# Interleaved feature tiles and paired loads in a split-precision encoder layer

## The chip, the cores and the metric

The kernel runs on 8 cores of one Trainium2 chip. The cores exchange nothing: each computes 64 of the 256 tokens for one half of the 4,096 output columns. The metric is the device time of the slowest core, in microseconds.

## The reference

One layer (DEPTH is 1) of an encoder: RMSNorm, attention with a gate path, and a gated add of a projected side input. Cut to what matters here:

```python
h = rms_norm(x, norm_g)                       # x: 256 x 4096
u = h @ attn_w_in                             # 4096 x (4096 q + 1024 k + 1024 v + 4096 z)
q, k, v, z = split(u)
q, k = rms_norm(q, q_g), rms_norm(k, k_g)     # per head of 128
s = q @ k.T * scale - slopes * |t - s|        # masked where |t - s| > 128, and a sink logit
o = softmax([s, sink])[..., :-1] @ v
x = x + (o * silu(z)) @ attn_w_out            # 4096 x 4096
gate = sigmoid(rms_norm(x, ple_g) @ ple_w_gate)   # 4096 x 4096
out = x + (p @ ple_w_proj) * gate             # p: 256 x 256
```

## The kernel before

All products are done in two parts: a 32-bit operand is split into a high part, rounded to the matmul's type, and a remainder. Each tile of weights goes through the same steps, and such a tile is called a unit (`UNITS`, 456 of them):

1. SP issues its load from HBM into the ring `raw_w` (128 partitions x `RAW_COLS` = 11,264 columns of 4 bytes), line 327. Before that it waits, at line 326, until VectorE has split the last unit whose place the load takes (`RAW_AFTER`).
2. ScalarE rounds it into `w_hi` (line 420), once the load's semaphore has come.
3. VectorE subtracts: `w_lo` = `raw_w` - `w_hi` (line 587), and counts `lo_done`. With that the place in `raw_w` is free.
4. TensorE multiplies with both (lines 770 and 771, or 780 to 782 for keys and values) and counts `unit_done`, which frees the places in `w_hi` and `w_lo` (a ring of 5,120 columns).

The order of the units is fixed by `make_units`. First come four input phases of 8 query heads and 2 key heads each. A phase takes 32 feature tiles (of 128 features) in turn, and for each an A unit (keys, values and four query heads, 1,024 columns, 512 KB) and a B unit (four query heads and the gate path z, 1,536 columns, 768 KB). Then the output stage has 128 units of 1,024 columns for `w_out`; between them the new x (x1) is built. The last stage has the units of `w_gate` and `w_proj`. The places in the ring are given out one unit after another by `ring`; a unit that doesn't fit before the end starts at column 0. Eight to eleven units fit.

In phase 0 the tokens are loaded too: ahead of each A unit SP loads a tile of the transposed x, 128 features x 256 tokens (128 KB, line 324), into one of eight slots (`x_st`), after ScalarE, VectorE and GpSimd have used its earlier content. ScalarE scales it by the norm's weights `g1` and rounds it (`token_hi`, line 424), VectorE makes the remainder (lines 591 and 593), GpSimd keeps the own tokens and adds up the squares (lines 348 to 355).

The attention of a phase runs while the units of the next phase (or of the output stage) come: its small instructions are put behind units at fixed places, by tables of offsets. At the start of a phase VectorE and ScalarE empty the accumulators: `kvs` (lines 615 and 436), the query sums `qs` (619) and the gate sums `zs` (624).

A tile of features is the same 128 consecutive features in x, in the weights and in `g1`. `add_x` (line 793) adds the own x to the output sums by products with the identity.

Of the kernel before, what the change touches and what calls it, by code (L numbers as in the profile page):

```python
# [39 lines left out]
KT = D_MODEL // P  # L40
# [11 lines left out]


RAW_COLS, W_COLS = 11264, 5120
X_RING = 8
ATT_A, ATT_B = 6, 7
PROJ_AT = 20
LAST_SMALL = 8
# [14 lines left out]
STORE_AFTER = 24  # L73
# [45 lines left out]
UNITS, FIRST = make_units()  # L119


def ring(cols):

    at, after, held, start = [], [], [], 0
    for u, unit in enumerate(UNITS):
        if start + unit.cols > cols:
            start = 0
        end = start + unit.cols
        under = [v for v in held if at[v] < end and start < at[v] + UNITS[v].cols]
        at.append(start)  # L130
        after.append(max([v + 1 for v in under] + after[-1:], default=0))
        held = [v for v in held if v not in under] + [u]
        start = end
    return at, after


RAW_AT, RAW_AFTER = ring(RAW_COLS)
W_AT, W_AFTER = ring(W_COLS)
RAW_SEMS = max(u - after for u, after in enumerate(RAW_AFTER)) + 1


PIECES = {0: [(0, 0, N, 0), (1, 0, N, N)], 1: [(2, 0, N, 2 * N)],
# [3 lines left out]
def encoder_layer(nc, xT, w_a, w_b, w_out, w_gate, w_proj, pT, g1T, g2T, q_gT, k_gT, sink, key_pos, own_pos, out):  # L146
    ctx = ExitStack()
    with ctx:
        def sb(name, shape, dt=F32):
            return ctx.enter_context(nc.sbuf_tensor(name, shape, dt))  # L150

        def sem(name):
            return ctx.enter_context(nc.semaphore(name))
# [41 lines left out]
        oT, go = kvs[:, 0, :], kvs[:, 1, :]  # L195
        z_low = S[0:OWN, :, :].rearrange("q j s -> q (j s)").rearrange("q (h j d) -> q h j d", h=2, d=HEAD_DIM)

        def x_st(kt):

            slot = kt % X_RING  # L200
            return S[:, slot, :] if slot < 4 else kvs[:, (slot - 4) // 2, (slot % 2) * SEQ:(slot % 2 + 1) * SEQ]

        dist = sb("dist", [P, SEQ])
        ident, ones = sb("ident", [P, P]), sb("ones", [P, 1])
        g1, g2 = sb("g1", [P, KT]), sb("g2", [P, KT])
        qg, kg = sb("qg", [P, 1]), sb("kg", [P, 1])
        slopes, nsink = sb("slopes", [P, PHASES * PAIRS]), sb("nsink", [P, PHASES * PAIRS])
        pos = sb("pos", [P, 1])
# [15 lines left out]
        x_in = [sem(f"x_in{k}") for k in range(X_RING)]  # L224
        x_hi, x_lo, x_squared, x_kept = sem("x_hi"), sem("x_lo"), sem("x_squared"), sem("x_kept")
        own_squares, sums_ps, ms_ready, r_ready = sem("own_squares"), sem("sums_ps"), sem("ms_ready"), sem("r_ready")
        g1_in, vec_in, pos_in, p_in = sem("g1_in"), sem("vec_in"), sem("pos_in"), sem("p_in")
# [23 lines left out]
        def raw(u):  # L251
            return raw_w[:, RAW_AT[u]:RAW_AT[u] + UNITS[u].cols]
# [10 lines left out]
        TOP, BOTTOM = slice(0, OWN), slice(OWN, P)  # L263
# [29 lines left out]

        @block.sync
        def _(sp):
            def source(unit):
                if unit.kind == "a":
                    return w_a[unit.part, unit.kt]
                if unit.kind == "b":
                    return w_b[unit.part, unit.kt]  # L300
                if unit.kind == "out":
                    return w_out[unit.part, unit.kt, unit.sub]
                if unit.kind == "proj":
                    return w_proj[unit.sub, unit.kt]
                if unit.part == 0:
                    return w_gate[unit.kt]
                block_of = w_gate[KT + (unit.part - 1) * KT // 2 + unit.kt // 2]
                return block_of[:, unit.kt % 2 * N:unit.kt % 2 * N + unit.cols]

            def store(piece):  # L310
                n = PIECE_NO[piece]
                _, lo, hi, col = piece
# [3 lines left out]
            for u, unit in enumerate(UNITS):  # L316
                if unit.kind == "a" and unit.part == 0:
                    kt = unit.kt
                    if kt >= X_RING:

                        sp.wait_ge(x_lo, kt - X_RING + 1)
                        sp.wait_ge(x_squared, kt - X_RING + 1)
                        sp.wait_ge(x_kept, kt - X_RING + 1)
                    sp.dma_start(x_st(kt), xT[kt]).then_inc(x_in[kt % X_RING], 16)
                if RAW_AFTER[u] > 0:
                    sp.wait_ge(lo_done, RAW_AFTER[u])
                sp.dma_start(raw(u), source(unit)).then_inc(raw_in[u % RAW_SEMS], 16)
                if u == FIRST["gate", 1] + STORE_AFTER:
# [8 lines left out]
        def _(pool):  # L337
# [27 lines left out]
            for p in range(PHASES):  # L365
# [12 lines left out]
                for j in range(PAIRS):  # L378
                    last = pool.tensor_scalar(S[:, j, :], dist[:, :], slopes[:, p * PAIRS + j:p * PAIRS + j + 1], None, ALU.mult)
# [34 lines left out]
        @block.scalar  # L414
        def _(act):
            def hi(u):
                act.wait_ge(raw_in[u % RAW_SEMS], 16 * (u // RAW_SEMS + 1))
                if W_AFTER[u] > 0:
                    act.wait_ge(unit_done, W_AFTER[u])
                nc.scalar.activation(split(w_hi, u), raw(u), ACT.Copy).then_inc(hi_done, 1)  # L420

            def token_hi(kt):
                act.wait_ge(x_in[kt % X_RING], 16 * (kt // X_RING + 1))
# [160 lines left out]
        def _(dve):  # L584
# [140 lines left out]
            dve.wait_ge(g1_in, 16)  # L725
# [41 lines left out]
        def _(pe):  # L767
# [19 lines left out]
            def add_x(part, sub):  # L787

                pe.wait_ge(x_kept, KT)
                pe.wait_ge(consts, 3)  # L790
                for b in range(2 * sub, 2 * sub + 2):
                    for k in range(N // P):
                        nc.tensor.matmul(ps[TOP, 4 * part + b, k * P:(k + 1) * P], xo[:, 16 * part + 4 * b + k, :], ident[:, :],
                                         start=False, stop=False)

            def products(u, unit):
# [117 lines left out]
            def x1_transposes(c):  # L914
# [96 lines left out]
```

## Time and profile before

| what | value |
|---|---|
| median of 3 runs | 856.86 us (852.98 to 858.04) |
| the profiled execution | 858.62 us |
| its span on the slowest core (7) | 856.8 us; all cores 849.7 to 856.8 us |
| busy: TensorE, VectorE, ScalarE, GpSimd | 728.9, 715.5, 610.8, 246.8 us |
| DMA | 276.07 MB, mean 322 GB/s over the span |

The page shows one execution on its slowest core. A view by stage shows for each stretch the busy time of each engine with its number of instructions, the clock granted to TensorE as a share of full speed, the share of time that the 16 DMA engines were busy, and what they moved. Phase 0 lies at 0 to 155 us, phases 1 to 3 from there to 525 us, the output stage up to about 725 us, the gate stage behind it.

### The profile page before, as it was taken

How to read it: one execution, taken by the hardware profiler on the slowest of the kernel's cores; microseconds unless marked ns; L12 is line 12 of the kernel's file. 1: busy time of each engine (PE TensorE's matmuls, PEld its weight loads, DVE VectorE, ACT ScalarE, POOL GpSimd, SP SyncE). 2: the span in 40 equal slices, each digit the busy share in tenths (PEclk: the TensorE clock that was granted, in tenths of full speed). 3: DMA queues.
4: the chain of work that ended last, by engine and by line, in shares of the span. 5: the costliest groups of instructions: out<-in, count | busy, mean ns of one | idle time of the engine just before them, and what ended most of it. 6: DMA issues, size and time to landing. Idle time of an engine off the chain costs nothing.

```text
span 856.8 us, 8530 instructions; the slowest of 8 cores (849.7 to 856.8 us)
## 1 busy us (share of the span) xinstructions
PE 728.9 (85%) x2886; PEld 521.1 (61%) x2886; DVE 715.5 (84%) x686; ACT 610.8 (71%) x693; POOL 246.8 (29%) x189
## 2 busy tenths in 40 slices
PE   4877887899999899999899999887787787777687
PEld 3555555688777688777687777565464454444354
DVE  5989999978888878887978878979778788888786
ACT  4666667776776867776866776877866687767665
POOL 3656777154041064041072041062300000000310
PEclk9999999988899888899988899999999999999989
DMA  8999999999999999999999999999999999999993
GB/s 267 321 304 315 327 321 336 330 339 332 333 327 340 332 333 326 339 341 315 342 338 326 341 318 337 335 330 334 297 337 331 320 346 319 338 313 341 317 325 125
DMA packets 71868, 276.07 MB, mean 322 GB/s; under 512 B 8784, under 2 KB 13264, under 8 KB 71824
## 3 DMA queue, kind: packets, MB, share of 16 engines
q1 hardware_dynamic: 70672, 275.28, 97.4%
q10 hardware_dynamic: 1152, 0.24, 0.3%
q8 instruction: 23, 0.38, 0.2%
q14 instruction: 21, 0.17, 0.1%
HBM read 274.97 MB, written 0.52 MB: 322 GB/s over the span
## 4 chain that ended last, share of the span: by engine, by line
DMA 60%; DVE 24%; ACT 9%; PE 4%; issue 2%; SPq 0%; ACTq 0%; DVEq 0%
DMA raw_w<-in_w_b 38%; DVE w_lo L587 20%; DMA raw_w<-in_w_out 15%; ACT w_hi L420 8%; DMA raw_w<-in_w_gate 7%; PE ps L770 1%; PE ps L771 1%; DVE aT L591 1%; DVE qs L619 1%; PE ps L855 1%; PE ps L857 1%; PE ps L856 1%; DVE zs L624 0%; DVE over_aT L693 0%; DVE aT L593 0%
## 5 line engine op out<-in xcount | busy, mean ns | idle before, releaser
L587 DVE TENSOR_TENSOR w_lo<-raw_w,w_hi 128x1024 fp32r<-128x1024 f32 (+1 forms) x456 | 630.7, 1408 | 128.2 <-ACT w_hi L420 126.9
L420 ACT ACTIVATE w_hi<-raw_w 128x1024 fp32r<-128x1024 f32 (+1 forms) x456 | 529.0, 1170 | 230.3 <-DMA raw_w<-in_w_b 122.6
L770 PE MATMUL ps<-w_hi,aT 128*128 128x512 f32 x608 | 261.0, 429 | 37.7 <-DVE w_lo L587 30.4
L771 PE MATMUL ps<-w_lo,aT 128*128 128x512 f32 x608 | 250.0, 411 | 0.0
L770 PEld LDWEIGHTS ps<-w_hi,aT 128*128 128x128 f32 x608 | 122.1, 201 | 100.7 <-DVE w_lo L587 69.8
L770 PE MATMUL ps<-w_hi,goS 128*128 128x512 f32 x256 | 113.4, 443 | 42.8 <-DVE w_lo L587 40.0
L780 PE MATMUL ps<-w_hi,aT 128*128 128x512 f32 x256 | 109.6, 428 | 37.3 <-DVE w_lo L587 33.9
L771 PEld LDWEIGHTS ps<-w_lo,aT 128*128 128x128 f32 x608 | 122.4, 201 | 22.2
L782 PE MATMUL ps<-w_hi,aT 128*128 128x512 f32 x256 | 104.3, 407 | 0.0
L781 PE MATMUL ps<-w_lo,aT 128*128 128x512 f32 x256 | 104.1, 406 | 0.0
L770 PEld LDWEIGHTS ps<-w_hi,goS 128*128 128x128 f32 x256 | 48.9, 191 | 90.6 <-DVE w_lo L587 80.1
L771 PE MATMUL ps<-w_lo,goS 128*128 128x512 f32 x256 | 102.5, 401 | 0.0
L780 PEld LDWEIGHTS ps<-w_hi,aT 128*128 128x128 f32 x256 | 50.9, 199 | 66.0 <-issue 43.6
L782 PEld LDWEIGHTS ps<-w_hi,aT 128*128 128x128 f32 x256 | 50.8, 198 | 11.1
L781 PEld LDWEIGHTS ps<-w_lo,aT 128*128 128x128 f32 x256 | 51.2, 200 | 8.5
L771 PEld LDWEIGHTS ps<-w_lo,goS 128*128 128x128 f32 x256 | 49.4, 193 | 6.8
L355 POOL TENSOR_TENSOR over_P<-over_P 128x256 f32<-128x256 f32 x31 | 49.4, 1593 | 2.4
L390 POOL TENSOR_TENSOR zs<-zs,qs 128x512 f32<-128x512 f32 x4 | 5.2, 1298 | 147.3 <-ACT qs L483 147.3
L367 POOL TENSOR_TENSOR rstd<-ss,mhalf 128x8 f32<-128x8 f32 x4 | 6.6, 1662 | 113.7 <-DVE ss L642 113.7
L401 POOL TENSOR_TENSOR p_raw<-p_raw,mhalf 64x1 f32<-64x1 f32 x1 | 1.5, 1490 | 116.3 <-DVE p_raw L711 116.3
L398 POOL TENSOR_TENSOR goS<-kvs,goS 128x512 fp32r<-128x512 f32 x4 | 8.9, 2230 | 80.2 <-ACT goS L490 80.2
L394 POOL TENSOR_SCALAR zs<-zs,rinv 128x128 f32<-128x128 f32 x16 | 30.3, 1909 | 0.4
(128 smaller groups left out, 509.9 us busy)
## 6 DMA issues: line engine op xcount, KB each, us to landing
raw_w<-in_w_b SPq DMA_DIRECT2D x128, 768.0 KB, 12.5
raw_w<-in_w_a SPq DMA_DIRECT2D x128, 512.0 KB, 12.7
raw_w<-in_w_out SPq DMA_DIRECT2D x128, 512.0 KB, 14.7
raw_w<-in_w_gate SPq DMA_DIRECT2D x60, 512.0 KB, 15.2
S<-in_xT SPq DMA_DIRECT2D x16, 128.0 KB, 14.5
kvs<-in_xT SPq DMA_DIRECT2D x16, 128.0 KB, 14.1
raw_w<-in_w_proj SPq DMA_DIRECT2D x4, 512.0 KB, 15.0
raw_w<-in_w_gate SPq DMA_DIRECT2D x8, 256.0 KB, 12.9
```

What stands on the lines that cost most here:

```text
L355: pool.tensor_tensor(sq_sum, sq_sum, x_sq[:, kt % 2, :], ALU.add).then_inc(own_squares, 1)
L394: last = pool.tensor_scalar(zs[:, j, :], zs[:, j, :], rinv[:, j:j + 1], None, ALU.mult)
L398: pool.tensor_tensor(goS[:, p * HEADS:(p + 1) * HEADS, 1, :], go.rearrange("q (h t) -> q h t", t=OWN), goS[:, p * HEADS:(p + 1) * HEADS, 0 ...
L420: nc.scalar.activation(split(w_hi, u), raw(u), ACT.Copy).then_inc(hi_done, 1)
L587: nc.vector.tensor_tensor(split(w_lo, u), raw(u), split(w_hi, u).bitcast(F32), ALU.subtract).then_inc(lo_done, 1)
L591: nc.vector.scalar_tensor_tensor(aT_rest[:, kt, :], x_st(kt), g1[:, kt:kt + 1], aT_top[:, kt, :].bitcast(F32), ALU.mult, ALU.subtract)
L619: last = nc.vector.tensor_tensor(qs[hh * OWN:(hh + 1) * OWN], low_heads(2, hh, TOP), q_low[:, hh], ALU.add)
L770: nc.tensor.matmul(ps[:, bank, :], stationary, split(w_hi, u, col, N), start=first, stop=False)
L771: return nc.tensor.matmul(ps[:, bank, :], stationary, split(w_lo, u, col, N), start=False, stop=last)
L780: nc.tensor.matmul(ps[:, t, :], top, whi, start=kt == 0, stop=False)
L781: nc.tensor.matmul(ps[:, t, :], top, wlo, start=False, stop=False)
L782: nc.tensor.matmul(ps[:, t, :], rest, whi, start=False, stop=kt == KT - 1)
```

## The change

The features are dealt to tiles in another way. A block of four tiles holds 512 consecutive features, and tile i of a block takes feature 4q + i for partition q. So the rows of four tiles that belong to one partition lie next to each other in HBM, and a load can take several tiles with one long row for each partition. Nothing in the inputs' layout changes.

- The tokens come in blocks of four tiles, one load of 512 KB with rows of 4 KB, into one of two block buffers (the same memory as the eight slots). The first four tiles are still loaded one by one, with rows of 1 KB.
- In the input phases the A units of two neighbouring feature tiles come in one load of 1 MB (rows of 8 KB), and so do the two B units (1.5 MB, rows of 12 KB). The first four feature tiles of phase 0 are loaded one by one.
- In the output stage two units come in one load of 1 MB: in part 0 the two halves of a feature tile, in part 1 the units of two neighbouring tiles. These are two rows of 4 KB for each partition, 512 KB or 1 MB apart in HBM.
- `ring` gives out places by loads, and a place is free when the last unit of the earlier load has been split. The order in which units are rounded, split and multiplied is the same, and so is the ring's size. There are 268 loads of weights instead of 456.
- `g1` comes in the old order and is sorted on the chip: four small matmuls with the identity and four copies on VectorE, ahead of everything else. `add_x` writes its sums to every fourth column.

```diff
+X_BLOCK = 4
+PAIR_ALL = True
+def make_loads():
...
+        together = [u]
+        if unit.kind in "ab" and unit.kt % 2 == 0 and (unit.part or unit.kt >= X_BLOCK):
+            together.append(u + 2)
+        elif PAIR_ALL and unit.kind == "out" and unit.part == 0:
+            together.append(u + 1)
+        elif PAIR_ALL and unit.kind == "out" and unit.kt % 2 == 0:
+            together.append(u + 1)
...
-def ring(cols):
+def ring(cols, groups):
...
+    for units in groups:
+        width = sum(UNITS[u].cols for u in units)
+        if start + width > cols:
             start = 0
+        end = start + width
+        under = [h for h in held if h[0] < end and start < h[1]]
+        after.append(max([h[2] + 1 for h in under] + after[-1:], default=0))
+        held = [h for h in held if h not in under] + [(start, end, max(units))]
...
+RAW_AT, RAW_AFTER = ring(RAW_COLS, LOADS)
+W_AT, W_AFTER = ring(W_COLS, UNIT_ORDER)
...
+                    rows = (w_a if unit.kind == "a" else w_b)[unit.part].rearrange("k p c -> (k p) c")
+                    rows = rows.rearrange("(m q i) c -> m q i c", q=P, i=X_BLOCK)
+                    i = unit.kt % X_BLOCK
+                    return rows[unit.kt // X_BLOCK, :, i:i + count]
                 if unit.kind == "out":
+                    if count == 2 and unit.part == 0:
+                        return w_out[0, unit.kt].rearrange("s q c -> q s c")
+                    if count == 2:
+                        return w_out[1, unit.kt:unit.kt + 2, unit.sub].rearrange("k q c -> q k c")
...
+                    if m == 0:
+                        sp.dma_start(x_st(kt), blocks[0, :, kt]).then_inc(x_first[kt], 16)
+                    elif kt % X_BLOCK == 0:
+                        if m >= 2:
+                            sp.wait_ge(x_lo, X_BLOCK * (m - 1))
+                            sp.wait_ge(x_squared, X_BLOCK * (m - 1))
+                            sp.wait_ge(x_kept, X_BLOCK * (m - 1))
+                        sp.dma_start(x_block(m), blocks[m].rearrange("q i s -> q (i s)")).then_inc(x_in[m % 2], 16)
+                if RAW_AFTER[n] > 0:
+                    sp.wait_ge(lo_done, RAW_AFTER[n])
...
-            act.dma_start(g1[:, :], g1T).then_inc(g1_in, 16)
-            act.wait_ge(g1_in, 16)
+            act.dma_start(g1_rows, g1T).then_inc(g1_in, 16)
+            act.wait_ge(g1_ready, 1)
...
+            pe.wait_ge(consts, 1)
+            pe.wait_ge(g1_in, 16)
+            for i in range(X_BLOCK):
+                last = nc.tensor.matmul(ps[0:P // X_BLOCK, ATT_A, i * KT:(i + 1) * KT],
+                                        ident[:, :].rearrange("q (t i) -> q i t", i=X_BLOCK)[:, i], g1_rows,
+                                        start=True, stop=True)
+            last.then_inc(g1_picked, 1)
```

On SP, the program of before has in phase 0, from the fifth feature tile on, a token tile, an A unit and a B unit in turn (`in_xT` is the transposed x, `S` and `kvs` hold its tiles, `lo_done` is VectorE's count of split units):

```order
L324 DMA kvs<-in_xT 128x256
L327 DMA raw_w<-in_w_a 128x1024
L327 DMA raw_w<-in_w_b 128x1536 [waits lo_done]
L324 DMA kvs<-in_xT 128x256
L327 DMA raw_w<-in_w_a 128x1024 [waits lo_done]
L327 DMA raw_w<-in_w_b 128x1536 [waits lo_done]
...
L324 DMA S<-in_xT 128x256 [waits x_kept,x_squared,x_lo]
```

At the same place SP now has a block of four token tiles, and then pairs of A and of B units:

```order
L378 DMA kvs<-in_xT 128x1024
L385 DMA raw_w<-in_w_a 128x2048 [waits lo_done]
L385 DMA raw_w<-in_w_b 128x3072 [waits lo_done]
L385 DMA raw_w<-in_w_a 128x2048 [waits lo_done]
L385 DMA raw_w<-in_w_b 128x3072 [waits lo_done]
L378 DMA S<-in_xT 128x1024 [waits x_kept,x_squared,x_lo]
```

One block load stands where four token tiles stood, and one load of weights where two stood; each waits for a single count of split units.

At the head of VectorE's program before, behind the 32 settings of `slopes`, the first token tile follows at once:

```order
L723 MEMSET slopes 64x1 x32
L591 SCALAR_TENSOR_TENSOR aT<-S,g,aT 128x256 [waits x_hi,g1_in]
L593 SCALAR_TENSOR_TENSOR aT<-S,g,aT 128x64
L587 TENSOR_TENSOR w_lo<-raw_w,w_hi 128x1024 [waits hi_done]
```

Now the copies of the sorted `g1` (from TensorE's four matmuls, `g1_picked`) stand between them:

```order
L782 MEMSET slopes 64x1 x32
L788 COPY g<-ps 32x32 [waits g1_picked]
L788 COPY g<-ps 32x32 x3
L650 SCALAR_TENSOR_TENSOR aT<-S,g,aT 128x256 [waits x_hi,g1_ready]
L652 SCALAR_TENSOR_TENSOR aT<-S,g,aT 128x64
L646 TENSOR_TENSOR w_lo<-raw_w,w_hi 128x1024 [waits hi_done]
```

Four copies and a wait for TensorE have moved ahead of the first split; behind them VectorE's order is unchanged.

## Rows read from the trace of the kernel before

**Rows 1.** Busy time of each engine by stage, slowest core; last: granted clock, DMA share, GB/s.

```profile
core 7: us, PE busy (x) PEld busy (x) DVE busy (x) ACT busy (x) POOL busy (x), PEclk, DMA share, GB/s
40.00:150.00 110.00, 88.44 (x335) 61.76 (x334) 102.84 (x103) 71.83 (x74) 76.11 (x73) 0.97 0.99 320
160.00:285.00 125.00, 119.39 (x498) 94.53 (x498) 103.67 (x90) 91.51 (x104) 35.79 (x20) 0.92 1.00 333
285.00:410.00 125.00, 119.05 (x488) 92.92 (x486) 102.74 (x88) 91.63 (x102) 35.90 (x19) 0.91 1.00 332
410.00:525.00 115.00, 109.56 (x453) 86.43 (x454) 95.47 (x83) 85.72 (x101) 32.05 (x18) 0.91 1.00 334
535.00:605.00 70.00, 57.09 (x232) 37.57 (x230) 60.21 (x63) 54.41 (x74) 19.86 (x13) 0.98 0.99 328
640.00:700.00 60.00, 44.55 (x157) 25.35 (x156) 48.45 (x44) 44.47 (x52) 1.91 (x1) 1.00 1.00 333
700.00:790.00 90.00, 71.78 (x272) 43.61 (x272) 76.78 (x73) 67.09 (x78) 1.49 (x1) 0.98 1.00 328
...
600.00:640.00 40.00, 30.06 (x129) 21.13 (x130) 29.38 (x32) 30.03 (x38) 7.39 (x5) 0.96 0.98 315
```

**Rows 2.** The page's packets and its DMA queues (packets, MB, share of 16 engines' span).

```profile
DMA packets 71868, 276.07 MB, mean 322 GB/s; under 512 B 8784, under 2 KB 13264, under 8 KB 71824
...
q1 hardware_dynamic: 70672, 275.28, 97.4%
q10 hardware_dynamic: 1152, 0.24, 0.3%
```

**Rows 3.** The chain that ended last, as shares of the span: engines, then lines.

```profile
DMA 60%; DVE 24%; ACT 9%; PE 4%; issue 2%; SPq 0%; ACTq 0%; DVEq 0%
DMA raw_w<-in_w_b 38%; DVE w_lo L587 20%; DMA raw_w<-in_w_out 15%; ACT w_hi L420 8%; DMA raw_w<-in_w_gate 7%; PE ps L770 1%; PE ps L771 1%; DVE aT L591 1%; DVE qs L619 1%; PE ps L855 1%; PE ps L857 1%; PE ps L856 1%; DVE zs L624 0%; DVE over_aT L693 0%; DVE aT L593 0%
```

**Rows 4.** Waits of the DMA queue SP: us in total, times, longest.

```profile
SPq L327 <- DVE w_lo L587: 645.5, 437, 5.0
```

**Rows 5.** DMA issues, KB each, median us from issue to landing.

```profile
raw_w<-in_w_b SPq DMA_DIRECT2D x128, 768.0 KB, 12.5
raw_w<-in_w_a SPq DMA_DIRECT2D x128, 512.0 KB, 12.7
...
out<-over_aT SPq DMA_DIRECT2D x2, 64.0 KB, 2.0
```

**Rows 6.** Groups of instructions by line and shape: busy us, mean ns | idle before.

```profile
L587 DVE TENSOR_TENSOR w_lo<-raw_w,w_hi 128x1024 fp32r<-128x1024 f32 x320 | 398.8, 1256 | 62.0 <-ACT w_hi L420 60.8
L420 ACT ACTIVATE w_hi<-raw_w 128x1024 fp32r<-128x1024 f32 x320 | 336.9, 1056 | 104.4 <-DMA raw_w<-in_w_out 46.8 <-DMA raw_w<-in_w_gate 27.1 <-DMA raw_w<-in_w_a 23.0
...
L587 DVE TENSOR_TENSOR w_lo<-raw_w,w_hi 128x1536 fp32r<-128x1536 f32 x128 | 234.4, 1831 | 66.2 <-ACT w_hi L420 66.1
L420 ACT ACTIVATE w_hi<-raw_w 128x1536 fp32r<-128x1536 f32 x128 | 190.4, 1488 | 125.9 <-DMA raw_w<-in_w_b 122.6 <-PE ps L771 3.1
```

**Rows 7.** The first 8 us: two stretches, then ScalarE in order of time.

```profile
0.00:4.00 4.00, 0.00 (x0) 0.00 (x0) 1.89 (x32) 0.21 (x1) 1.00 (x10) 1.00 0.32 56
4.00:8.00 4.00, 0.00 (x0) 0.00 (x0) 0.68 (x2) 1.60 (x3) 0.58 (x2) 1.00 0.88 250
...
5.09 0.51 ACT L424 ACTIVATE aT<-S,g 128x256 fp32r<-128x256 f32 x1
7.98 1.06 ACT L420 ACTIVATE w_hi<-raw_w 128x1024 fp32r<-128x1024 f32 x1 [2.38 <-DMA raw_w<-in_w_a]
```

**Rows 8.** VectorE in order of time at the start of phase 2.

```profile
285.15 1.38 DVE L619 TENSOR_TENSOR qs<-ps,over_P 64x512 f32<-64x512 f32 x2
286.56 1.38 DVE L624 TENSOR_TENSOR zs<-ps,S 64x512 f32<-64x512 f32 x2
```

**Rows 9.** The loads of in_w_a issued from 285 to 410 us.

```profile
DMA to landing us min/median/max: 9.7/12.5/13.7
```

**Rows 10.** One stretch of phase 1, columns as in the first group.

```profile
180.00:185.00 5.00, 5.00 (x20) 4.15 (x20) 3.46 (x4) 3.85 (x6) 4.61 (x5) 0.81 0.99 341
```

More of the change, by code:

```diff
@@ L54 @@
 RAW_COLS, W_COLS = 11264, 5120
-X_RING = 8
+X_BLOCK = 4
+PAIR_ALL = True
+X_BLOCKS = KT // X_BLOCK
 ATT_A, ATT_B = 6, 7
@@ L119 @@
 UNITS, FIRST = make_units()
-def ring(cols):
-    at, after, held, start = [], [], [], 0
+def make_loads():
+    loads, taken = [], set()
     for u, unit in enumerate(UNITS):
-        if start + unit.cols > cols:
-            start = 0
[L128 to L133, printed above, removed]
+        if u in taken:
+            continue
+        together = [u]
[5 more added lines that the diff above has]
+            together.append(u + 1)
+        loads.append(tuple(together))
+        taken |= set(together)
+    return loads
+LOADS = make_loads()
+UNIT_ORDER = [(u,) for u in range(len(UNITS))]
+def ring(cols, groups):
+    at, after, held, start = {}, [], [], 0
+    for units in groups:
+        width = sum(UNITS[u].cols for u in units)
+        if start + width > cols:
+            start = 0
+        end = start + width
+        under = [h for h in held if h[0] < end and start < h[1]]
+        after.append(max([h[2] + 1 for h in under] + after[-1:], default=0))
+        held = [h for h in held if h not in under] + [(start, end, max(units))]
+        for u in units:
+            at[u] = start
+            start += UNITS[u].cols
     return at, after
-RAW_AT, RAW_AFTER = ring(RAW_COLS)
-W_AT, W_AFTER = ring(W_COLS)
-RAW_SEMS = max(u - after for u, after in enumerate(RAW_AFTER)) + 1
+RAW_AT, RAW_AFTER = ring(RAW_COLS, LOADS)
+W_AT, W_AFTER = ring(W_COLS, UNIT_ORDER)
+LOAD_OF = {u: n for n, units in enumerate(LOADS) for u in units}
+RAW_SEMS = max(n - min(LOAD_OF[u] for u in range(after, len(UNITS))) for n, after in enumerate(RAW_AFTER)) + 1
 PIECES = {0: [(0, 0, N, 0), (1, 0, N, N)], 1: [(2, 0, N, 2 * N)],
@@ L196, in encoder_layer, with x_block, x_here @@
         z_low = S[0:OWN, :, :].rearrange("q j s -> q (j s)").rearrange("q (h j d) -> q h j d", h=2, d=HEAD_DIM)
+        def x_block(m):
+            return kvs[:, :, :].rearrange("q t c -> q (t c)") if m % 2 else S[:, :, :].rearrange("q j s -> q (j s)")
         def x_st(kt):
-            slot = kt % X_RING
-            return S[:, slot, :] if slot < 4 else kvs[:, (slot - 4) // 2, (slot % 2) * SEQ:(slot % 2 + 1) * SEQ]
+            return x_block(kt // X_BLOCK)[:, kt % X_BLOCK * SEQ:(kt % X_BLOCK + 1) * SEQ]
+        def x_here(engine, kt):
+            m = kt // X_BLOCK
+            if m == 0:
+                engine.wait_ge(x_first[kt], 16)
+            else:
+                engine.wait_ge(x_in[m % 2], 16 * ((m + m % 2) // 2))
         dist = sb("dist", [P, SEQ])
@@ L223, in encoder_layer @@
         hi_done, lo_done, unit_done = sem("hi_done"), sem("lo_done"), sem("unit_done")
-        x_in = [sem(f"x_in{k}") for k in range(X_RING)]
+        x_first = [sem(f"x_first{k}") for k in range(X_BLOCK)]
+        x_in = [sem("x_in_even"), sem("x_in_odd")]
         x_hi, x_lo, x_squared, x_kept = sem("x_hi"), sem("x_lo"), sem("x_squared"), sem("x_kept")
         own_squares, sums_ps, ms_ready, r_ready = sem("own_squares"), sem("sums_ps"), sem("ms_ready"), sem("r_ready")
-        g1_in, vec_in, pos_in, p_in = sem("g1_in"), sem("vec_in"), sem("pos_in"), sem("p_in")
+        g1_in, g1_picked, g1_ready = sem("g1_in"), sem("g1_picked"), sem("g1_ready")
+        vec_in, pos_in, p_in = sem("vec_in"), sem("pos_in"), sem("p_in")
         ident_zero, consts, nsink_ready = sem("ident_zero"), sem("consts"), sem("nsink_ready")
@@ L314, in store @@
                 sp.dma_start(out[:, col:col + hi - lo], gs[:, col:col + hi - lo]).then_inc(stored, 16)
-            for u, unit in enumerate(UNITS):
+            blocks = xT.rearrange("k p s -> (k p) s").rearrange("(m q i) s -> m q i s", q=P, i=X_BLOCK)
+            for n, units in enumerate(LOADS):
+                u = units[0]
+                unit = UNITS[u]
                 if unit.kind == "a" and unit.part == 0:
                     kt = unit.kt
[L319 to L328, printed above, removed]
+                    m = kt // X_BLOCK
+                    if m == 0:
+                        sp.dma_start(x_st(kt), blocks[0, :, kt]).then_inc(x_first[kt], 16)
[7 more added lines that the diff above has]
+                    sp.wait_ge(lo_done, RAW_AFTER[n])
+                place = raw_w[:, RAW_AT[u]:RAW_AT[u] + len(units) * unit.cols]
+                data = source(unit, len(units))
+                if len(data.shape) == 3:
+                    place = place.rearrange("q (i c) -> q i c", i=len(units))
+                sp.dma_start(place, data).then_inc(raw_in[n % RAW_SEMS], 16)
+                if FIRST["gate", 1] + STORE_AFTER in units:
                     for piece in PIECES[0]:
@@ L416, in hi @@
             def hi(u):
-                act.wait_ge(raw_in[u % RAW_SEMS], 16 * (u // RAW_SEMS + 1))
+                n = LOAD_OF[u]
+                act.wait_ge(raw_in[n % RAW_SEMS], 16 * (n // RAW_SEMS + 1))
                 if W_AFTER[u] > 0:
@@ L724, in _ @@
             last.then_inc(slopes_ready, 1)
-            dve.wait_ge(g1_in, 16)
+            dve.wait_ge(g1_picked, 1)
+            per_block = P // X_BLOCK
+            for s in range(X_BLOCK):
+                last = nc.vector.tensor_copy(
+                    g1[s * per_block:(s + 1) * per_block, :].rearrange("q (m i) -> q m i", i=X_BLOCK),
+                    ps[0:per_block, ATT_A, 0:X_BLOCK * KT].rearrange("q (i m s) -> q m i s", i=X_BLOCK, s=X_BLOCK)[:, :, :, s])
+            last.then_inc(g1_ready, 1)
+            dve.wait_ge(g1_ready, 1)
             for u, unit in enumerate(UNITS):
@@ L791, in add_x @@
                 for b in range(2 * sub, 2 * sub + 2):
-                    for k in range(N // P):
-                        nc.tensor.matmul(ps[TOP, 4 * part + b, k * P:(k + 1) * P], xo[:, 16 * part + 4 * b + k, :], ident[:, :],
+                    columns = ps[TOP, 4 * part + b, :].rearrange("t (q i) -> t i q", i=X_BLOCK)
+                    for k in range(X_BLOCK):
+                        nc.tensor.matmul(columns[:, k], xo[:, 16 * part + 4 * b + k, :], ident[:, :],
                                          start=False, stop=False)
```

12 lines of the change are left out of this document (5 added, 7 removed).

## The prediction

> **What bounds the kernel now.** I read the table by stage first. The last two columns of [rows 1] are to be seen together: in every full stage the 16 DMA engines are busy for 0.99 to 1.00 of the time, while they move 328 to 334 GB/s; only phase 0 (320 GB/s) and the short stage of x1 (315) lie below. VectorE is busy for 103 of 125 us in phases 1 to 3, ScalarE for 92. Then the queues [rows 2]: the loads' queue fills 97.4% of 16 engines' span. Its 70,672 packets can be counted off the program: 488 loads x 128 rows = 62,464, five stores x 64 rows = 320, and 16 for each of the 493 transfers = 7,888, together exactly 70,672. So a row of a tile is one packet, whether it has 4 or 6 KB, and each transfer adds 16 small ones (most of the 8,784 under 512 B). The chain [rows 3] agrees: 60% DMA, and the rest is chiefly VectorE's remainder (L587) and ScalarE's rounding (L420), which free the place for the next load. SP waits for that remainder 437 times [rows 4], yet a load lands 12.5 us after its issue [rows 5], although its own 512 or 768 KB take 1.6 or 2.4 us at 333 GB/s. So some 10 us of other loads stand ahead of it, and the engines never run dry. The bound is the engines' time per byte; the depth of the ring is only a cushion.
>
> **The token blocks.** 28 of 32 token tiles now come as seven loads with rows of 4 KB, in place of 28 with rows of 1 KB: 3,584 packets become 896, with the same bytes. No row shows a 1 KB packet alone, but phase 0 alone has them: its 110 us at 320 GB/s would take 110 x 320 / 333 = 105.7 us at the rate of phases 1 to 3. That is 4.3 us; the seven tiles of those 28 outside that window could add a third, 5.7 at most. The other end is nothing: VectorE is busy for 102.84 of these 110 us [rows 1], so 93% full, and may hold the phase. I take 4.3.
>
> **Longer rows.** 124 pairs of weight loads (62 of A, 62 of B) save 124 x 128 = 15,872 packets. The price of a packet beside its bytes follows from two mixes. The three stages of 4 KB rows alone move 328, 333 and 328 GB/s, mean 329.7; phases 1 to 3, half 4 and half 6 KB rows, move 333, 332 and 334, mean 333.0. With 16 engines that is 198.8 ns for 4,096 B and 246.0 ns for 5,120 B; 47.2 ns per 1,024 B, so 10 ns are left per packet. If the 4 KB stages are taken at 333 it is 0, at 328 it is 15. The spread is as large as the value, so I take half of 10: 15,872 x 5 ns / 16 = 5.0 us, with 0 and 14.9 as ends. The transfers fall from 493 to 284: 124 fewer of A and B, 64 of the output stage, 21 of x. Each has 16 small packets. ACT's queue, with packets of 208 B on average, takes 0.3% x 16 x 856.8 us / 1,152 = 36 ns for one [rows 2]; a completion has less in it. 209 x 16 x 36 ns / 16 = 7.5 us is the upper end, 0 the lower; I take 2.0.
>
> The Trainium skill, "DMA: Bandwidth & Descriptors", section "Anatomy of one DMA", prices a DMA at about 2.0 us plus its bytes at 436 GB/s, and its rules for kernel authors ask for at least 1 MiB in one. By that, 209 fewer transfers would be worth some 418 us. This trace disagrees: with rates of 332 to 334 GB/s and the engines busy throughout [rows 1], a 512 KB load follows the one before it after 1.6 us, so the fixed part is hidden behind the queue, and the sum does not use it.
>
> **What the pairs cost: the cushion.** The ring keeps its 11,264 columns, but a place is freed only when the last tile of a pair is split. Call two feature tiles a round: A pair, B pair, 5,120 columns, 2.62 MB, 7.87 us at 333 GB/s. The ring holds two rounds; the A pair of round n+2 needs the lower part of the second A tile of round n. Count from the moment at which the B pair of round n has landed, with [rows 6]: ScalarE rounds B (1.49 us) and VectorE then splits it (1.83), to 3.32; the second A tile, rounded meanwhile, is split by 3.32 + 1.26 = 4.58. The queue then holds what is left of round n+1: 7.87 - 4.58 = 3.3 us, where it was 10 before. The B pair is freed at 4.58 + 1.83 = 6.4, and by then the A pair stands in the queue. A transfer's way to its first byte is at most 2.0 us (a 64 KB store landed in that time [rows 5]); I take 1, since most of the 2.0 is its own way to landing. So the margin is 2.3 us (1.3 at the other end).
>
> That margin is for the slowest engine, which sets the landing; the others are ahead. The start shows by how much [rows 7]: in 8 us the queue moved 4 x 56 + 4 x 250 = 1,224 KB, while the first token tile and the first A tile, landed at 7.98, are only 655 KB. The mean engine was thus 569 KB, 1.7 us, ahead of the slowest. If leads lie evenly between 0 and 3.4 us, (3.4 - 2.3) / 3.4 = 32% of the engines pass the margin, by 0.55 us on average: 0.18 us of mean idleness a round, 11 us over 62 rounds. Running dry also shortens the leads and leaves the memory to the other engines, so I take 8; the ends are 0 and 40 (margin 1.3: 62% by 1.05 us, 0.65 us a round).
>
> At the start of a phase VectorE puts the sums of q and z (1.38 + 1.38 us, [rows 8]) ahead of the next remainder, and ScalarE three copies. In the kernel before this ate into 10 us: the lowest A landing of phase 2 is 9.7 us against a median of 12.5 [rows 9]. Now 2.76 us stand against a margin of 2.3, with engines 1.7 us ahead in the mean: I take 1 us for each of the four ends of phases, 4 in all, between 0 and 4 x 2.76 = 11. The new wait of a token block (four tiles split, squared and kept) stands on SP ahead of an A pair that waits for a later remainder anyway, so it adds nothing; behind any of these waits on SP stand only further loads.
>
> **What costs nothing.** The output stage keeps its packets; its place in the ring is freed 1.06 x 2 + 1.26 = 3.4 us after a pair lands, with 8,192 columns (12.6 us) behind it, so 9 us of queue remain: 0. The reordering of g1 adds four small matmuls and four copies between g1's landing and the first rounding of tokens; the first token rounding started at 5.09 us and took 0.51, and the first weights came at 7.98 [rows 7], which hides 2.4 us; without that cover it would cost 2 us once. The strided columns of the added x are 64 matmuls, all behind a queue of loads.
>
> A rule of the same page, section "Latency and other measured facts", speaks against the output pairs: copies with a row pitch of 512 KiB ran at 207 GB/s, those at full rate at 214. An output pair fetches for each partition two rows 512 KB or 1 MB apart, so by that figure this stage's 67 MB would take some 7 us more. No run here shows such a pitch; rival D has the mechanism with the case's own rows.
>
> **Sum.** The profiled execution took 858.6 us, its span 856.8. 858.6 - 4.3 - 5.0 - 2.0 + 8 + 4 = 859.3. That execution is 1.8 us above the median of the runs shown (856.86), so against the median the forecast is 857.5 us: within the 1% that a measurement of this kernel can tell from no change.
>
> **Rivals.**
> A (the forecast). The saved packets and the thinner cushion about cancel: 849 to 866. Also here: nothing is gained because TensorE holds. At a granted clock of 0.81 (a mean over its two levels, 1.2 and 2.4 GHz) it is busy 5.00 of 5.00 us with 20 products [rows 10], 0.25 us each; a round's 28 products take 7.0 us of 7.87, before attention's own. Then phases 1 to 3 keep their pace and the time is some 4 us longer.
> B, slower: the queue runs dry in each round. The place is the A pair's issue after the second A tile; it decides when the way to the first byte is 2 us, or the mean lead over 2 us. With margin 1.3 and the start's lead the price is up to 40 us; leads shrink where engines wait, so 25, and 11 at the ends of phases: 858.6 - 11.3 + 25 + 11 - 1.8 = 881.5. For it: [rows 7]; and no stage has yet run with such a short queue. Against it: while one engine waits the rest read faster.
> C, faster: the packet costs the full 10 ns and the leads stay small. 858.6 - 4.3 - 9.9 - 2.0 - 1.8 = 840.6. For it: the two mixes. Against it: the 4 KB stages scatter by 1.5%, and 640 to 700 us reaches 333 already.
> D, slower: two distant rows in turn read worse. At the rate of the worst stage, 315 instead of 330 GB/s, the output stage's 203 us become 213: 857.5 + 10 = 867.
>
> **Chances.** A 0.40, B 0.30, C 0.25, D 0.05. The range reaches from C to B: 841 to 882. Faster by over 1% (below 848.3): C, 0.26 with A's edge. Slower (above 865.4): most of B and D, 0.34. Within 1%: 0.40.
>
> **What the next profile shows.** Right: the loads' queue loses 15,872 + 2,688 packets of rows and 16 x 209 small ones, to 48,768; phase 0 near 330 GB/s; landing of an A pair near 6.5 us, of a B pair near 10; DMA share in phases 1 to 3 just below 1.00. B would show shares of 0.95 and less with rates under 325; C rates of 337 and more; D the output stage alone slower. Wrong in its root would be a share of 1.00 with a landing time still above 12 us, or a TensorE that stalls the rounding.

## The result and the profile after

The changed kernel takes 889.37 us (median of 4 runs, 888.06 to 892.03) where the kernel before took 855.44 (4 runs, 852.98 to 858.04): a ratio of 1.04, with an interval of 1.0356 to 1.0444. That is 34 us slower, and above the range of the prediction. The profiled execution took 888.32 us, its span on core 2 886.5 us.

The table by stage of the changed kernel answers to [rows 1], with the same columns:

```profile
core 2: us, PE busy (x) PEld busy (x) DVE busy (x) ACT busy (x) POOL busy (x), PEclk, DMA share, GB/s
40.00:150.00 110.00, 88.64 (x324) 63.23 (x324) 99.11 (x100) 67.90 (x73) 72.32 (x69) 0.90 0.93 305
160.00:285.00 125.00, 109.02 (x450) 84.43 (x450) 97.12 (x89) 83.56 (x98) 31.93 (x19) 0.94 0.94 308
285.00:410.00 125.00, 111.60 (x462) 85.67 (x460) 97.16 (x83) 86.70 (x102) 33.53 (x19) 0.94 0.93 316
410.00:525.00 115.00, 100.93 (x428) 79.02 (x428) 89.55 (x75) 77.00 (x92) 24.12 (x14) 0.96 0.90 311
640.00:700.00 60.00, 48.16 (x196) 31.04 (x196) 49.09 (x46) 45.39 (x55) 9.78 (x6) 1.00 1.01 334
```

Read the last two columns first. In all four input phases the DMA share has fallen from 0.99 to 1.00 to 0.90 to 0.94, and the rates from 320 to 334 GB/s to 305 to 316: the DMA engines now stand idle for 6 to 10% of the time. The output stage is as it was, 334 GB/s. In phases 1 to 3 TensorE, VectorE and ScalarE are all less busy than before, so none of them has become the bound. The time is lost in the input phases alone: ScalarE's last rounding of a B unit starts at 530.72 us in the trace of the kernel before and at 567.36 us here, 36.6 us later, while the span grew by 29.7 us.

The page's queues and landings, and SP's waits (total, times, longest), answer to [rows 2, 4, 5]:

```profile
DMA packets 49962, 276.04 MB, mean 311 GB/s; under 512 B 5440, under 2 KB 6336, under 8 KB 34048
...
q1 hardware_dynamic: 48768, 275.27, 93.2%
...
raw_w<-in_w_b SPq DMA_DIRECT2D x62, 1536.0 KB, 9.8
raw_w<-in_w_out SPq DMA_DIRECT2D x64, 1024.0 KB, 11.6
raw_w<-in_w_a SPq DMA_DIRECT2D x62, 1024.0 KB, 7.2
```

```profile
SPq L385 <- DVE w_lo L646: 751.8, 246, 11.3
```

The 48,768 packets are exactly those that the prediction counted. An A pair lands 7.2 us after its issue, of which its own 1 MB takes 3.15 us at 333 GB/s: little stands ahead of it in the queue. The prediction had 6.5 us for an A pair and 10 for a B pair, which takes 9.8. SP's longest wait for a split has grown from 5.0 us to 11.3.

A steady stretch of phase 2, first SP's loads, then ScalarE, in order of time (start, duration, what it waited for):

```profile
337.11 0.33 SPq L385 DMA_DIRECT2D raw_w<-in_w_a  x1
339.10 0.33 SPq L385 DMA_DIRECT2D raw_w<-in_w_b  x1
345.34 0.33 SPq L385 DMA_DIRECT2D raw_w<-in_w_a  x1
347.21 0.33 SPq L385 DMA_DIRECT2D raw_w<-in_w_b  x1
353.06 0.33 SPq L385 DMA_DIRECT2D raw_w<-in_w_a  x1
355.33 0.33 SPq L385 DMA_DIRECT2D raw_w<-in_w_b  x1
361.84 0.33 SPq L385 DMA_DIRECT2D raw_w<-in_w_a  x1
```

```profile
340.90 4.76 ACT L479 ACTIVATE w_hi<-raw_w 128x1536 fp32r<-128x1536 f32 x4 [2.67 <-DMA raw_w<-in_w_b]
348.41 1.49 ACT L479 ACTIVATE w_hi<-raw_w 128x1536 fp32r<-128x1536 f32 x1 [2.75 <-DMA raw_w<-in_w_b]
```

A B pair has landed at 340.90, and the next A pair is issued at 345.34, 4.4 us later (the prediction had 4.58). The B load follows the A load after some 2 us, and for the next 6 us nothing enters the queue. Three rounds take 361.84 - 337.11 = 24.7 us, 8.24 each, against the 7.87 that 2.62 MB need at 333 GB/s. Yet the engines hardly stand idle in this stretch; the last two columns are again DMA share and GB/s:

```profile
340.00:348.00 8.00, 7.41 (x35) 5.84 (x35) 5.79 (x5) 4.76 (x4) 8.00 (x6) 0.91 0.97 342
348.00:356.00 8.00, 7.88 (x34) 5.88 (x33) 5.88 (x6) 6.03 (x6) 7.92 (x5) 1.00 1.00 316
```

More of the phase's idle time lies near its start: the share is 0.84 from 295 to 329.6 us and 0.96 from there to 393.9.

The start of phase 2, where VectorE puts the sums of q and z ahead of a split [rows 8], first by stretches, then VectorE, then SP:

```profile
308.00:312.00 4.00, 1.63 (x6) 1.05 (x6) 3.04 (x3) 3.98 (x7) 0.00 (x0) 1.00 0.98 415
312.00:316.00 4.00, 3.18 (x10) 2.32 (x11) 3.93 (x4) 3.62 (x8) 0.00 (x0) 0.82 0.16 32
```

```profile
310.62 1.38 DVE L678 TENSOR_TENSOR qs<-ps,over_P 64x512 f32<-64x512 f32 x2
312.02 1.38 DVE L683 TENSOR_TENSOR zs<-ps,S 64x512 f32<-64x512 f32 x2
```

```profile
303.73 0.33 SPq L385 DMA_DIRECT2D raw_w<-in_w_b  x1
314.69 0.33 SPq L385 DMA_DIRECT2D raw_w<-in_w_a  x1
```

SP issues nothing for 11 us, and from 312 to 316 us the engines are busy for 0.16 of the time: 4 x 0.84 = 3.4 us idle at one end of a phase.

The first 8 us answer to [rows 7]:

```profile
0.00:4.00 4.00, 0.00 (x0) 0.00 (x0) 1.89 (x32) 0.00 (x0) 0.78 (x8) 1.00 0.31 35
4.00:8.00 4.00, 0.66 (x8) 0.55 (x8) 0.14 (x1) 1.28 (x1) 0.81 (x2) 1.00 0.90 131
```

Here is a second thing. From 4 to 8 us the share is 0.90, as before (0.88), but the rate is 131 GB/s in place of 250. No ring is full yet and nothing is paired yet; apart from the sorting of `g1`, only the place of the rows in HBM has changed. All eight cores show it: 128 to 135 GB/s now, 217 to 280 before. The engines are busy and slow.

### The profile page after: what moved, and what is told of

The parts are those of the page before. It is cut to its first block, busy times and chain, and to the rows that moved or that the text cites. A ratio compares the mean times of both kernels' runs of the same rounds, so it can differ in the third digit from the quotient of the medians.

```text
span 886.5 us, 8324 instructions; the slowest of 8 cores (874.5 to 886.5 us)
## 1 busy us (share of the span) xinstructions
PE 727.3 (82%) x2894; PEld 519.7 (59%) x2894; DVE 711.8 (80%) x690; ACT 596.9 (67%) x693; POOL 238.6 (27%) x189
## 3 DMA queue, kind: packets, MB, share of 16 engines
q1 hardware_dynamic: 48768, 275.27, 93.2%
## 4 chain that ended last, share of the span: by engine, by line
DMA 56%; DVE 30%; ACT 9%; issue 2%; PE 2%; SPq 1%; ACTq 0%; DVEq 0%
DMA raw_w<-in_w_b 36%; DVE w_lo L646 25%; DMA raw_w<-in_w_out 14%; ACT w_hi L479 8%; DMA raw_w<-in_w_gate 7%; DVE zs L683 1%; DVE aT L650 1%; SPq L385 0%; DVE qs L678 0%; DVE nm L722 0%; PE ps L923 0%; DVE over_aT L752 0%; DVE aT L652 0%; PE ps L837 0%; PE ps L925 0%
## 5 line engine op out<-in xcount | busy, mean ns | idle before, releaser
L479 ACT ACTIVATE w_hi<-raw_w 128x1024 fp32r<-128x1024 f32 (+1 forms) x456 | 518.4, 1166 | 264.6 <-DMA raw_w<-in_w_b 163.5
L413 POOL TENSOR_TENSOR over_P<-over_P 128x256 f32<-128x256 f32 x31 | 43.5, 1403 | 2.4
L459 POOL TENSOR_TENSOR p_raw<-p_raw,mhalf 64x1 f32<-64x1 f32 x1 | 3.8, 3762 | 113.9 <-DVE p_raw L770 113.9
L456 POOL TENSOR_TENSOR goS<-kvs,goS 128x512 fp32r<-128x512 f32 x4 | 6.6, 1646 | 86.7 <-ACT goS L549 86.7
L437 POOL TENSOR_SCALAR S<-dist,slopes 128x256 f32<-128x256 f32 x16 | 28.9, 1823 | 0.0
```

## The experiments

Two theories stood after this reading. *Late freeing*: a pair's place comes free too late, the queue runs dry (rival B), and the share falls. *Spacing*: the four tiles of a block lie interleaved, so a load reads rows that lie 16 KB (A) or 24 KB (B) apart with gaps between, and such rows are read more slowly with the engines busy; the kernel before read each tile as one contiguous piece. Rivals were the output pairs (rival D) and that nothing but the pairs matters. Ratios are against the kernel before on the same chip.

**Pairs only in the input phases.**

```diff
-PAIR_ALL = True
+PAIR_ALL = False
```

> The changed kernel with the output stage's units loaded one by one again; everything else as changed. Theory dry ring (the pairs of the input phases free their places late, and the DMA engines run dry there): the loss stays, 885 to 893 us, DMA share in phases 1 to 3 at 0.91 to 0.94. Rival output pairs (the two distant rows cost, or they thin the cushion at the stage's start): 865 us or less.

Measured: 894.38 us, 1.0467 [1.0407, 1.0527]. That is 1 us above the range of the theory; without output pairs nothing is won back. Rival D falls here.

**Interleaved, but no pairs at all.** The token blocks and the sorting of `g1` stay.

```diff
-PAIR_ALL = True
+PAIR_ALL = False
+PAIR_IN = False
...
-        if unit.kind in "ab" and unit.kt % 2 == 0 and (unit.part or unit.kt >= X_BLOCK):
+        if unit.kind in "ab" and PAIR_IN and unit.kt % 2 == 0 and (unit.part or unit.kt >= X_BLOCK):
```

> The changed kernel with the interleaved features and the token blocks, but every unit loaded alone, so its place is freed as before. Theory dry ring: the loss goes, 848 to 857 us, DMA share of phases 1 to 3 back at 0.99 to 1.00, A and B units landing after 12 us or more. Rival interleaving (rows spaced by 16 and 24 KB in HBM are read slower than rows that follow each other): 870 us or more with a DMA share of 1.00 and rates under 325 GB/s.

Measured: 888.36 us, 1.0418 [1.0389, 1.0447]. Freeing is as early as in the kernel before, and the loss is still there. Its stages 4 to 8, 160 to 285 and 285 to 410 us, and its B loads:

```profile
4.00:8.00 4.00, 0.66 (x8) 0.56 (x8) 0.68 (x4) 1.28 (x1) 0.81 (x2) 1.00 0.85 124
160.00:285.00 125.00, 114.27 (x472) 90.58 (x470) 97.94 (x90) 84.69 (x99) 31.97 (x19) 0.90 0.99 307
285.00:410.00 125.00, 113.62 (x444) 87.76 (x444) 98.83 (x85) 89.76 (x102) 34.52 (x19) 0.88 0.98 314
...
raw_w<-in_w_b SPq DMA_DIRECT2D x128, 768.0 KB, 13.6
```

A share of 0.98 to 0.99 and landings of 13.6 us say that the queue is full; yet the rates are 307 and 314. That is not late freeing.

**Output pairs alone**: as the last one, with `PAIR_ALL = True`.

> As interleaved_singles, but with the output stage's pairs as changed. Theory dry ring: within 3 us of interleaved_singles, since the output stage keeps 9 us of queue. If the pairs save completions worth something, it is 1 to 4 us faster than interleaved_singles; if two distant rows in turn are read worse, 5 to 10 us slower.

Measured: 890.17 us, 1.0443 [1.0401, 1.0486], no different from the one without them; 640 to 700 us runs at 332 GB/s.

**Units in the order A A B B.** A pair's two tiles are now split one right behind the other, so that its place comes free early; loads and spacing stay. The order of the roundings and of the products changes with it.

```diff
-        for kt in range(KT):
-            units += [Unit("a", p, kt, 0, A_COLS), Unit("b", p, kt, 1, B_COLS)]
+        for kt in range(0, KT, 2):
+            units += [Unit("a", p, k, 0, A_COLS) for k in (kt, kt + 1)]
+            units += [Unit("b", p, k, 1, B_COLS) for k in (kt, kt + 1)]
...
-            together.append(u + 2)
+            together.append(u + 1)
```

> The changed kernel with one edit: in the input phases the two A units of a pair are processed one after the other, then the two B units (A A B B in place of A B A B). Same loads, rows, ring and bytes. The A pair's place is then freed 3.4 us after that pair has landed, with 8,192 columns (12.6 us) in the ring behind it, the B pair's 4.8 us after it has landed, with 7,168 columns (11 us): 9 and 6 us of queue in place of 3.3. Theory dry ring: 845 to 862 us, DMA share of phases 1 to 3 at 0.98 or more. Rival long rows (1 and 1.5 MB loads or their rows are slower in themselves): no change, 885 us or more.

Measured: 859.89 us, 1.0086 [1.0059, 1.0112]. Of the 34 us only 7 are left, and an A pair lands after 10.8 us instead of 7.2. The stage 285 to 410 us has a share of 0.98 again:

```profile
285.00:410.00 125.00, 118.81 (x478) 95.47 (x477) 101.23 (x87) 91.14 (x105) 34.13 (x19) 0.86 0.98 328
```

So both theories have something: freeing is most of the loss with pairs, spacing all of it without.

**Rows laid together.** Three kernels in which the host lays the bytes of each load of the input phases, and of the first four token tiles, as one contiguous piece, with the same values in the same tiles: no pairs anywhere, the changed kernel's pairs, and pairs in the order A A B B. The kernel's side of it, for the weights:

```diff
-                    rows = (w_a if unit.kind == "a" else w_b)[unit.part].rearrange("k p c -> (k p) c")
-                    rows = rows.rearrange("(m q i) c -> m q i c", q=P, i=X_BLOCK)
-                    i = unit.kt % X_BLOCK
-                    return rows[unit.kt // X_BLOCK, :, i:i + count]
+                    tiles = (w_a if unit.kind == "a" else w_b)[unit.part]
+                    if count == 1:
+                        return tiles[unit.kt]
+                    rows = tiles.rearrange("k p c -> (k p) c")[unit.kt * P:(unit.kt + 2) * P]
+                    return rows.rearrange("(q i) c -> q (i c)", i=2)
```

> As interleaved_singles, but the host lays the weights of each feature tile as one piece, so the rows of a load follow each other in HBM (4 and 6 KB apart, not 16 and 24 KB); instructions, loads' sizes and places in the ring are the same. Theory spaced rows (the loss of interleaved_singles is the spacing of its rows in HBM): 845 to 855 us, 332 to 336 GB/s in phases 1 to 3, and 250 GB/s or more from 4 to 8 us. Rival other parts (token blocks, the sorting of g1, the strided sums): 880 us or more.

> The changed kernel, with the two tiles of each pair laid as one piece by the host, so the 8 and 12 KB rows of a load follow each other in HBM. Order A B A B, the same ring. Theory dry ring: still slow, 868 to 890 us, DMA share of phases 1 to 3 at 0.95 or less. Theory spaced rows alone: 845 to 856 us with a share of 0.98 or more. If both act and add, between: some 870 us.

> As rows_together_pairs, in the order A A B B: neither spaced rows nor a late place. If these two are the whole loss, it is faster than before: 838 to 852 us, 333 to 340 GB/s in phases 1 to 3. If loads of 1 and 1.5 MB cost something else, 856 us or more, as pairs_aabb.

Measured: 851.0 us, 0.9988 [0.9975, 1.0]; 878.98 us, 1.0323 [1.0268, 1.0378]; 851.3 us, 0.9987 [0.9975, 0.9999]. Without pairs the slowest core moves 163 and 210 GB/s in the first two stretches of 4 us, where the spaced rows had 34 and 124. With pairs in the order A B A B the stage 285 to 410 us keeps its low share:

```profile
285.00:410.00 125.00, 110.31 (x461) 85.00 (x460) 99.41 (x85) 86.14 (x100) 32.73 (x19) 0.95 0.94 314
```

In the order A A B B the theory's 333 to 340 GB/s were not reached on the slowest core (331 to 332). With the runs above this makes a table:

| loads and order | rows spaced | rows together |
|---|---|---|
| single loads | 1.0418 | 0.9988 |
| pairs, A B A B (spaced: the change) | 1.0400 | 1.0323 |
| pairs, A A B B | 1.0086 | 0.9987 |

Down the right column freeing stands alone: 1.0323 - 0.9987 = 0.0336, 28.6 us of the 852.11 that the kernel before took there. In the left one it is 1.0400 - 1.0086 = 0.0314, 27 us. Along the rows spacing stands alone: 4.3% with single loads, 0.8% and 1.0% with pairs, whose rows are twice as long. The 0.8% alone is hardly clear of the intervals (its own is 0.7 either way); the 1.0% and the 4.3% are. The two losses add up within the intervals: 0.0336 + 0.0099 - 0.0013 = 0.0422, against the 0.04 measured. So the change exchanged one loss for the other: pairing cures most of what interleaving costs, and brings the late freeing.

Where the expected gain of 11.3 us went is to be read from the kernel with rows together in the order A A B B: the stage 285 to 410 us, then ScalarE's waits (total, times, longest).

```profile
285.00:410.00 125.00, 122.95 (x487) 100.66 (x487) 104.82 (x88) 93.19 (x105) 33.99 (x19) 0.82 0.97 332
...
ACT w_hi L482 <- DMA raw_w<-in_w_b: 78.6, 48, 6.1
ACT w_hi L482 <- PE ps L841: 54.1, 69, 3.2
```

TensorE is busy for 122.95 of 125 us at a granted clock of 0.82, ScalarE waits 54.1 us for its products, and the DMA share is 0.97: on this core TensorE leaves hardly any room above the pace of before, 332 GB/s. That it alone takes the gain is not shown, since ScalarE waits longer, 78.6 us, for B loads, and no run had these pairs with TensorE much freer (121.9 to 123.5 us on the eight cores). Six of the other cores of this execution run the stage at 335 to 342 GB/s, where the cores of the kernel before had 331 to 336: some gain is there, but not on the core that counts.

**A shorter ring in the kernel before.** The input phases use only 5,120 or 7,680 of the 11,264 columns.

```diff
-        if start + unit.cols > cols:
+        if start + unit.cols > (IN_COLS if unit.kind in "ab" and cols == RAW_COLS else cols):
...
+IN_COLS = 5120
```

> The kernel before, with one edit: in the input phases the loads use 5,120 of the ring's 11,264 columns, so that about 3 us of other loads stand ahead at an issue, as by the count for the changed kernel's A pairs; rows, loads and order are those of before. Theory dry ring: 870 to 895 us, DMA share of phases 1 to 3 at 0.95 or less. Theory spaced rows alone: a short queue costs little, 853 to 862 us.

> The kernel before with 7,680 of the ring's columns for the input phases (before_short_ring had 5,120 and lost 95 us). By the count some 7 us of other loads then stand ahead at an issue instead of 3 (short) and 10 (before). Theory dry ring with leads between the DMA engines of some 3 us: most of the loss goes, 855 to 875 us, DMA share 0.96 to 1.00. If the loss is proportional to the missing columns, half of it stays: 895 to 905 us.

Measured: 946.98 us, 1.1105 [1.1073, 1.1137], and 857.58 us, 1.0032 [1.0011, 1.0052]. The stage 285 to 410 us and an A load in each, first with 5,120 columns:

```profile
285.00:410.00 125.00, 102.71 (x410) 76.65 (x410) 88.95 (x75) 75.68 (x84) 22.01 (x14) 0.92 0.86 282
...
raw_w<-in_w_a SPq DMA_DIRECT2D x128, 512.0 KB, 6.1
```

and with 7,680:

```profile
285.00:410.00 125.00, 114.50 (x489) 85.47 (x488) 103.48 (x87) 91.01 (x103) 34.04 (x19) 1.00 0.99 328
...
raw_w<-in_w_a SPq DMA_DIRECT2D x128, 512.0 KB, 8.8
```

With contiguous rows and single loads a thin queue alone shows what rival B describes: a low share and a low rate together. Its price missed the expectation: 95 us, where 18 to 43 were expected. So some 3 us of loads ahead, by the same count as for the pairs, do not fix the loss by themselves. The landing time tells the depth: for these loads 12.5 us [rows 5] and 8.8 are enough or nearly so, 6.1 is not.

**Rows padded apart.** As interleaved without pairs, but the host puts 4 KB behind each partition's four rows: they now lie 20 KB (A) and 28 KB (B) apart.

```diff
-                    i = unit.kt % X_BLOCK
-                    return rows[unit.kt // X_BLOCK, :, i:i + count]
+                    i = unit.kt % X_BLOCK * unit.cols
+                    return (w_a if unit.kind == "a" else w_b)[unit.part][unit.kt // X_BLOCK, :, i:i + unit.cols]
...
+        return _np.concatenate((rows, _np.zeros((KT // X_BLOCK, P, PAD_COLS), rows.dtype)), axis=2)
...
+PAD_COLS = 1024
```

> As interleaved_singles, but the host puts 4 KB of zeros, which are never read, behind the four tiles' row of each partition: the rows of a load lie 20 and 28 KB apart instead of 16 and 24. Theory aliasing (a distance of 16 KB, a power of two, is what is bad): 848 to 858 us. Rival broken piece (any rows that don't follow each other read slower): 875 to 890 us.

Measured: 854.97 us, 1.0002 [0.9988, 1.0016].

```profile
4.00:8.00 4.00, 0.66 (x8) 0.56 (x8) 0.73 (x4) 1.69 (x2) 0.81 (x2) 1.00 0.89 218
160.00:285.00 125.00, 113.86 (x499) 87.75 (x498) 104.53 (x93) 91.94 (x104) 37.41 (x20) 1.00 1.00 332
```

The gaps are larger than without the padding, and the loss is gone. So it isn't the gap between the rows, but this distance: 16 and 24 KB are read slowly, 20 and 28 KB at the full rate.

**One kind of rows spaced.** As the rows laid together without pairs, with A's rows 16 KB apart again, or B's 24 KB.

```diff
+                    if unit.kind == "a":
+                        rows = tiles.rearrange("k p c -> (k p) c").rearrange("(m q i) c -> m q i c", q=P, i=X_BLOCK)
+                        return rows[unit.kt // X_BLOCK, :, unit.kt % X_BLOCK]
```

> As rows_together_singles, but the A units (4 KB rows) are read 16 KB apart again, the B units stay together. Theory aliasing: most of the 37 us between rows_together_singles and interleaved_singles, 870 to 890 us. Rival broken piece: a share by the number of rows, about half, 865 to 872 us.

> As rows_together_singles, but the B units (6 KB rows) are read 24 KB apart again, the A units stay together. Theory aliasing: little, 850 to 860 us. Rival broken piece: about half of the loss, 865 to 872 us.

Measured: 870.01 us, 1.0212 [1.0154, 1.0269], and 865.68 us, 1.0133 [1.0094, 1.0172]. Both cost; the thought that only the power of two, 16 KB, would matter falls, as the rival that any broken piece reads slowly fell with the padded rows. Beside the 0.9988 of the kernel with all rows together the two make 2.2 and 1.5%, together 3.7 of the 4.3% that both cost at once.

## Why the prediction was wrong

- **Token blocks (4.3 us).** The prediction read the 320 GB/s of phase 0 from the slowest core [rows 1]; the eight cores of that execution have 320 to 331, mean 325, so that the term was nearer 110 x (1 - 325 / 333) = 2.6 us. With padded rows, and with rows together and no pairs, the cores have a mean of 332 there. The time of the slowest core didn't follow: 1.0002 and 0.9988; the mean span of all cores is 1.5 and 1.9 us shorter. In the changed kernel spacing and freeing cover it: 305.
- **Longer rows (5.0) and fewer transfers (2.0).** Pairs in the order A A B B and single loads, both with rows together, take 851.3 and 851.0 us: nothing seen of 7 us on the slowest core, 1.0 us in the mean span of all cores (843.8 and 844.8). The clause that the forecast named, TensorE holding at a clock of 0.81 [rows 10], fits the waits there, but was not tested. Whether a packet costs 0 or 10 ns where TensorE doesn't hold stays open. The 2.0 us for a transfer that the prediction quotes from the Trainium skill ("DMA: Bandwidth & Descriptors", section "Anatomy of one DMA") are stated there for transfers that GpSimd issues; here SP issues them.
- **The cushion: the step that failed by size.** "I take 8" for the rounds and "1 us for each of the four ends of phases" make 12; the order of units alone measures 27 to 28.6. The mechanism was right, down to the 4.4 us from a B pair's landing to the next issue; it was rival B's, with its low shares and rates. Its ends, 0 and 40 for the rounds and 0 and 11 for the phases, held the value; the choice near the low end did not. The trace divides it so: an end of a phase costs some 3.4 us where 1 was taken, about 13 us for four by estimate, which leaves some 15 for 62 rounds, 0.24 us each where 8 us mean 0.13. Two kept traces bear this out, on one core of each. By SP's issues, a round in the middle half of phases 1 to 3 takes 8.17 us with pairs and rows together, and 8.51 in the first and last quarters; two tiles of the kernel before take 7.93 and 7.88. That is 0.24 us for every round, and some 3 us more in each phase: about half of the loss each.
- **Missing: the spacing of the rows.** The prediction took the bytes of a load as equally cheap wherever they lie, except in the output pairs. In the changed kernel this is 0.8 to 1.0%, 7 to 8 us; without pairs it would be some 37.

  The rule that the prediction weighed for the output pairs alone (the Trainium skill, "DMA: Bandwidth & Descriptors", section "Latency and other measured facts") is on the pitch from one partition's row to the next, at large powers of two. In an output pair this pitch is 4 KB, and only a partition's two pieces lie 512 KB or 1 MB apart; so the rule was put in the wrong place, and the stage kept its 334 GB/s. The loads with a wide pitch were those of the input phases, though with 16 and 24 KB it is far below the smallest of that rule, 512 KiB, and 24 KB is no power of two. The remedy that the Trainium skill names there, to pad the pitch by a few KiB or to lay tiles out contiguously, agrees with both measurements here, 1.0002 and 0.9988.
- **What costs nothing.** The output stage: right, 334 GB/s, and no difference with or without its pairs. The sorting of `g1`: hidden, but with 0.3 us of room instead of 2.4. ScalarE's first rounding of tokens moved from 5.09 to 8.66 us and waited 1.06 us for the sorted `g1`; the first weights, themselves slow, came at 9.43:

```profile
8.66 0.51 ACT L483 ACTIVATE aT<-S,g 128x256 fp32r<-128x256 f32 x1 [1.06 <-DVE g L788]
9.43 1.06 ACT L479 ACTIVATE w_hi<-raw_w 128x1024 fp32r<-128x1024 f32 x1 [0.26 <-DMA raw_w<-in_w_a]
```

  The first token tile itself came late: its rows of 1 KB now lie 4 KB apart. It landed at 5.9 to 6.8 us on one core of each two neighbours, against 3.0 to 3.8 on all cores before. With padded weights, where the tokens still lie so, this is 5.8 to 6.1; with the tokens' rows together it is 3.0 to 3.8 on all cores, also where A's weights were spaced.
- **The sum.** Against 855.44 us: about +28 for freeing, +8 for spacing, -1 for all gains, 890; measured 889.37. The forecast had +12, 0 and -11.3.

## What to carry to other kernels

When loads are made larger in a ring of the same size, work out when a place comes free in the order in which its parts are used, and put parts that are loaded together next to each other in that order: A A B B instead of A B A B was worth 27 to 29 us here. When a load reads a slice out of longer rows, the distance between the slices is a cost of its own that busy shares don't show: here a share of 0.98 to 0.99 with a low rate was its sign, and 4 KB of padding told it from a thin queue. An expected saving at the bound of a kernel is worth at most what the next engine, here TensorE with 123 of 125 us, leaves of it on the slowest core.

## What the runs showed of the hardware

- Rows of 4 and 6 KB that lie 16 and 24 KB apart are read at 121 to 131 GB/s at the start of the run (4 to 8 us, slowest core) and, with single loads, at 300 to 314 in phases 1 to 3; 20 and 28 KB apart at 218 and 332 to 335. The start also holds the token rows. Why these distances was not tried.
- With A's rows 16 KB apart the cost falls unevenly on neighbouring cores. Spans and clocks of one execution with only A's rows spaced, cores 0 to 3:

```profile
core 0: 845.9 us, clock 0.984
core 1: 864.9 us, clock 0.978
core 2: 867.8 us, clock 0.974
core 3: 848.7 us, clock 0.973
```

  Of each two neighbours (0 and 1, 2 and 3, and so on to 6 and 7) one takes 845 to 849 us, no longer than with rows together (846 to 851), and the other 863 to 868, at nearly the same clock. In all four executions the two differ by 15 to 19 us, and it is not always the same one that is slower. With only B's rows spaced they differ by 2 to 12 us, in the kernel before by 4 to 7. The metric counts the slower one.
- The depth that the queue needs has an edge in the kernel before: landing times of 8.8 us cost 0.3%, 6.1 us 11%.
